# Four-layer block on one core: a reordered opening, last rows by quarters, and constant products ahead of the turning of X

## The edit

1. In the opening the angles leave DVE's queue; DVE begins with the sums. X's load is issued behind the landing of the third slot (`todo[2]`). ACT copies the identity into a new 128x128 tile `idle` and takes quarters 0 and 2 of the first norm (scale and copy), DVE scales 1 and 3; the projection's first products wait for two copies, of quarters 0 and 2.
2. The angles are worked out by DVE in its third piece of layer 0's projection, sine and cosine by ACT at the head of its fourth; the rotation on GpSimd waits for them.
3. The last slot of a rows phase is multiplied quarter by quarter, six products each; y is squared and summed by quarters, and in layers 2 and 3 DVE starts each quarter as soon as it is whole.
4. Between the last product and the turning of X, PE multiplies `idle` by itself, 28 times in layers 0 and 1 and 7 times in 2 and 3, into a bank that nobody reads.

```diff
+        idle = nc.alloc_sbuf_tensor_at("idle", [P, P], F32R, offset=stat_at + 4 * 384)
+        def idle_products(pe, n, bank):
+            for _ in range(n):
+                pe.matmul(PS[:, bank, 0:P], idle[:, :], idle[:, :], start=True, stop=True)
...
-        def norm_of(l, half, updated, banks=(1, 2, 3, 4)):
+        def norm_of(l, half, updated, banks=(1, 2, 3, 4), taken=(0, 1, 2, 3)):
-            state["h_hi"] = [hd.at(3 + k // 4) for k in range(KD)]
+            place = [taken.index(u) + 1 for u in range(4)]
+            state["hi_of"] = [[hd.at(max(place[2 * m + k // 4], place[k // 4])) for k in range(KD)] for m in range(TT)]
...
+            def act_scale_first(act, shifts):
+                act.wait_ge(*shifts)
+                for n, u in enumerate((0, 2)):
+                    act_scaled(act, u)
+                    take_hi(act, u, ta.at(n + 1))
+                for n, u in enumerate((1, 3)):
+                    take_hi(act, u, td.at(n + 1))
+            def dve_scale_first(dve):
+                dve_low(dve, 0)
+                dve_scale(dve, 1)
+                dve_low(dve, 2)
+                dve.wait_ge(*ld.at(1))
+                dve_scale(dve, 3)
+                for u in (1, 3):
+                    dve_low(dve, u)
...
 (start_phase)
-            norm = norm_of(0, 0, [x_in_sig.at(16)] * 4)
+            norm = norm_of(0, 0, [x_in_sig.at(16)] * 4, taken=(0, 2, 1, 3))
                 act.wait_ge(*cond_in.at(16))
-                act.dma_start(X[:, :, :], x_in).then_inc(*x_in_sig.dma())
                 act.activation(cond[:, 0, :], cond[:, 0, :], ACT.Silu).then_inc(*cond_ok.one())
-                act.wait_ge(*angles.at(1))
-                act.activation(rot[:, 0:2, :, :], rot[:, 2:4, :, :], ACT.Sin).then_inc(*sig("rotary_ready").one())
+                wait_slot(act, todo[2][1])
+                act.dma_start(X[:, :, :], x_in).then_inc(*x_in_sig.dma())
+                act.wait_ge(*inp.at(32))
+                act.activation(idle[:, :], ident, ACT.Copy)
-                norm[1][1](act)
+                norm[1][2](act, shifts.at(1))
...
 (rows_gemm_phase, last slot)
-                for m in range(TT):
+                for u, (m, side) in enumerate(QUARTERS):
                     for g in range(2):
                         for j, (x, w) in enumerate(pieces(a_hi, a_lo, w_hi, w_lo)):
-                            for side in range(2):
-                                mm = pe.matmul(PS[:, y_banks[2 * m + side], :], ...)
+                            mm = pe.matmul(PS[:, y_banks[u], :], ...)
-                    if m == 0:
+                    if u < 3:
                         mm.then_inc(*bd.one())
                 if norm:
+                    idle_products(pe, 28 if normed else 7, 0 if 0 not in y_banks else norm_banks[3])
                     norm[0](pe)
...
 (ACT, layers 0 and 1)
-                        act.activation(junk, PS[:, y_banks[2 * m]:y_banks[2 * m] + 2, :]..., ACT.Square, accum_out=sums[:, m:m + 1])
-                        act.activation(r[:, m:m + 1], sums[:, m:m + 1], ACT.Sqrt, bias=cst("eps"), scale=1.0 / D)
+                        act.activation(junk[:, u % 2, :], PS[:, y_banks[u], :], ACT.Square, accum_out=sums[:, u:u + 1])
+                        if side == 0:
+                            act.activation(first[:, m:m + 1], sums[:, u:u + 1], ACT.Identity, bias=cst("eps"), scale=1.0 / D)
+                        else:
+                            act.activation(r[:, m:m + 1], sums[:, u:u + 1], ACT.Sqrt, bias=first[:, m:m + 1], scale=1.0 / D)
 (DVE, layers 2 and 3)
-                    elif side == 0:
-                        wait_tokens(dve, m)
+                    elif not normed:
+                        wait_quarter(dve, u)
...
 (projection of layer 0, beside the products)
             def dve_beside(dve, order):
-                for _ in range(3):
-                    yield
+                yield
+                yield
+                if l == 0:
+                    rotary_angles(dve, order)
+                yield
             def act_beside(act):
                 for _ in range(3):
                     yield
+                if l == 0:
+                    act.wait_ge(*sig("angles_ready").at(1))
+                    act.activation(rot[:, 0:2, :, :], rot[:, 2:4, :, :], ACT.Sin).then_inc(*sig("rotary_ready").one())
             def rotation(pool, order):
+                if l == 0:
+                    pool.wait_ge(*sig("rotary_ready").at(1))
```

More of the change, by code:

```diff
@@ L788, in _ @@
                             norm[2][0](dve, order, m)
+                dve.tensor_copy(stat[:, 55:56], mods[:, 1, 0:1]).then_inc(*shifts.one())
                 for n in following:
                     split_lo(dve, n)
-                norm[2][1](dve, 0)
-                norm[2][2](dve)
+                norm[2][3](dve)
             close()
@@ L840, in rows_gemm_phase @@
             norm = norm_of(*next_norm, updated, norm_banks) if next_norm else None
[L841 to L842 removed]
+            junk, T = area(TEMP_AT, 2, WIDE), area(TEMP_AT + 1024, 2, WIDE)
+            sums, first, r = stat[:, 56:60], stat[:, 60:62], stat[:, 52:54]
             last = len(slots) - 1
@@ L904, in _ @@
                 if normed:
-                    for m in range(TT):
-                        wait_tokens(act, m)
-                        act.activation(junk, PS[:, y_banks[2 * m]:y_banks[2 * m] + 2, :].rearrange("p b c -> p (b c)"), ACT.Square,
-                                       accum_out=sums[:, m:m + 1]).then_inc(*ysq.one())
-                        act.wait_ge(*ysq.at(m + 1))
-                        act.activation(r[:, m:m + 1], sums[:, m:m + 1], ACT.Sqrt, bias=cst("eps"), scale=1.0 / D).then_inc(*yrt.one())
+                    for u, (m, side) in enumerate(QUARTERS):
+                        wait_quarter(act, u)
+                        act.activation(junk[:, u % 2, :], PS[:, y_banks[u], :], ACT.Square, accum_out=sums[:, u:u + 1]).then_inc(*ysq.one())
+                        act.wait_ge(*ysq.at(u + 1))
+                        if side == 0:
+                            act.activation(first[:, m:m + 1], sums[:, u:u + 1], ACT.Identity, bias=cst("eps"),
+                                           scale=1.0 / D).then_inc(*yhalf.one())
+                        else:
+                            act.wait_ge(*yhalf.at(m + 1))
+                            act.activation(r[:, m:m + 1], sums[:, u:u + 1], ACT.Sqrt, bias=first[:, m:m + 1],
+                                           scale=1.0 / D).then_inc(*yrt.one())
                 if norm:
```

107 lines of the change are left out of this document (54 added, 53 removed).

## What the kernel has to compute

```python
mod = silu(c) @ w_mod[l] + b_mod[l]
sh1, sc1, gt1, sh2, sc2, gt2 = split(mod, 6)
h = rms_norm(x, g0) * (1 + sc1) + sh1
x = x + gt1 * rms_norm(mixer(h) @ w_o, g1)
h = rms_norm(x, g2) * (1 + sc2) + sh2
x = x + gt2 * rms_norm(act(h @ w_up) @ w_down, g3)
```

## Baseline

| what | value |
|---|---|
| median of 3 runs | 1532.19 us |
| the profiled execution's own time | 1532.16 us |
| its span | 1530.4 us |
| PE busy | 1438.1 us (94%) |
| DVE busy | 1086.0 us (71%) |
| ACT busy | 755.3 us (49%) |
| mean granted clock of PE | 0.979 |

### Profiler output for the unedited kernel

The page is one execution under the profiler, slowest core; times in us unless marked ns, Lnnn a source line. Parts: engine busy times, 40 slices in busy tenths (PEclk is TensorE's granted clock), DMA queues, the critical chain, the costliest instruction groups (busy, mean ns, idle before and its releaser), DMA issues.

```text
span 1530.4 us, 24329 instructions
## 1 busy us (share of the span) xinstructions
PE 1438.1 (94%) x10096; PEld 1329.2 (87%) x10096; DVE 1086.0 (71%) x1447; ACT 755.3 (49%) x1060; POOL 404.1 (26%) x391
## 2 busy tenths in 40 slices
PE   1999899998999899998998898999989999999998
PEld 1988799976998799876998888999889998799986
DVE  7777887799567687799676567776478677565644
ACT  3546465434656465434775346343364344544432
POOL 0121220397121020496000321101439222220022
PEclk9999799999999799999999999999999999999999
DMA  9773669798352469798342025776557556455650
GB/s 391 291 306 116 229 254 347 286 348 333 110 193 85 175 261 346 297 348 301 138 165 97 1 98 203 296 289 257 192 188 280 227 214 220 152 203 211 230 196 28
DMA packets 49501, 340.69 MB, mean 223 GB/s; under 512 B 6640, under 2 KB 7024, under 8 KB 9072
## 3 DMA queue, kind: packets, MB, share of 16 engines
q1 hardware_dynamic: 46224, 333.04, 58.5%
q10 hardware_dynamic: 3168, 6.10, 1.1%
HBM read 338.04 MB, written 1.08 MB: 222 GB/s over the span
## 4 chain that ended last, share of the span: by engine, by line
PE 73%; DVE 12%; POOL 9%; issue 3%; ACT 2%; DMA 0%; POOLq 0%; ACTq 0%; DVEq 0%
PE PS L552 48%; PE PS L824 14%; POOL acts_hi_lo L806 5%; POOL acts_hi_lo L808 4%; DVE ring L458 2%; DVE weights_hi_lo L447 2%; PE PS L874 2%; DVE spare L709 1%; DVE X L944 1%; PE PS L664 1%; PE PS L2409 1%; DVE arena L943 1%; PE PS L1485 1%; PE PS L2070 1%; PE PS L2085 1%
## 5 line engine op out<-in xcount | busy, mean ns | idle before, releaser
L447 DVE TENSOR_TENSOR weights_hi_lo<-ring,weights_hi_lo 128x1024 fp32r<-128x1024 f32 x426 | 550.4, 1314 | 274.7 <-ACT weights_hi_lo L438 273.4
L438 ACT ACTIVATE weights_hi_lo<-ring 128x1024 fp32r<-128x1024 f32 x426 | 444.8, 1058 | 493.5 <-PE PS L552 279.3
L552 PE MATMUL PS<-hi,weights_hi_lo 128*128 128x256 f32 x3456 | 551.5, 281 | 12.4 <-ACT hi L683 11.9
L552 PEld LDWEIGHTS PS<-hi,weights_hi_lo 128*128 128x128 f32 x3456 | 470.2, 189 | 14.6 <-issue 13.7
L824 PE MATMUL PS<-weights_hi_lo,acts_hi_lo 128*128 128x512 f32 x1584 | 377.6, 399 | 3.8 <-DVE weights_hi_lo L447 2.3
L824 PEld LDWEIGHTS PS<-weights_hi_lo,acts_hi_lo 128*128 128x128 f32 x1584 | 298.4, 189 | 77.3 <-issue 3.7
L552 PE MATMUL PS<-lo,weights_hi_lo 128*128 128x256 f32 x1728 | 345.6, 281 | 0.0
L806 POOL CAST acts_hi_lo<-arena 128x256 fp32r<-128x256 f32 x142 | 132.4, 933 | 795.1 <-PE PS L824 437.6
L552 PEld LDWEIGHTS PS<-lo,weights_hi_lo 128*128 128x128 f32 x1728 | 265.5, 189 | 0.8
L458 DVE CUSTOM_DVE_ANT_0 ring<-ring,cond 128x1024 f32<-128x1024 f32 x192 | 253.2, 1357 | 0.0
L808 POOL TENSOR_TENSOR acts_hi_lo<-arena,acts_hi_lo 128x256 fp32r<-128x256 f32 x142 | 170.1, 1198 | 11.3
(11 more groups left out here) (358 smaller groups left out, 1077.5 us busy)
## 6 DMA issues: line engine op xcount, KB each, us to landing
ring<-in_stream_dram SPq DMA_DIRECT2D x313, 1024.0 KB, 4.9
gate_row<-gate_rows_dram ACTq DMA_DIRECT2D x8, 512.0 KB, 3.8
constS<-in_const_dram SPq DMA_DIRECT2D x1, 1856.0 KB, 8.6
cond<-in_rows_dram SPq DMA_DIRECT2D x2, 512.0 KB, 5.2
X<-in_x_dram ACTq DMA_DIRECT2D x1, 1024.0 KB, 11.4
smallS<-in_small_dram SPq DMA_DIRECT2D x1, 883.0 KB, 12.5
out_dram<-X SPq DMA_DIRECT2D x2, 256.0 KB, 2.0
out_dram<-X ACTq DMA_DIRECT2D x2, 256.0 KB, 2.0
```

Of the source, the lines that this page charges most:

```text
L438: act.activation(wsp[:, g % 2, 0, at:at + HALF], ring[:, n % RING, at:at + HALF], ACT.Copy).then_inc(*ready.one())
L447: dve.tensor_tensor(wsp[:, g % 2, 1, at:at + HALF], ring[:, n % RING, at:at + HALF], wsp[:, g % 2, 0, at:at + HALF].bitcast(F32), ALU.subt ...
L552: mm = pe.matmul(o, lhs, rhs, start=k + g + j == 0, stop=k == KD - 1 and j == 2, skip_group_check=True)
```

## On the chip

Faster: a run takes 0.68% less time than it did.

The changed kernel takes 1521.94 us, the median of 7 runs (1518.82 to 1525.31), beside 1531.07 us for the kernel before (7 runs, 1529.53 to 1533.25). The medians lie 9.1 us apart. The ratio estimated from all these runs is 0.9932 with a 95% interval of 0.9919 to 0.9944, so the kernel is faster by 0.6 to 0.8%. The forecast was 1519.7, with a range of 1516 to 1526.

A forecast was written before the change was run, and what follows sets the result against it. PE, busy 94% of the span, was taken as the bound, with gains only where it stands still. Opening 3.4, layers 0 and 1 5.5, layers 2 and 3 2.3, very end 1.3: 1532.2 - 12.5 = 1519.7 us, range 1516 to 1526.

The forecast's parts named there:

- Opening, PE's start: Start of layer 0's projection: PE's first product comes at 36.9 instead of 39.62, 2.7 us earlier.
- The work behind that start: Opening: the remaining subtraction, scaling and copy end at 39.5 instead of near 41.6, 2.1 us earlier.
- Opening, the angles moved: Layer 0's projection: DVE's wait before the gate covers the angles' 4.14 us; gain 2.1 to 3.4 us, 3.4 taken.
- rival 2: Projection: angles not covered, full DVE hands on the delay, opening brings nothing; gain 9.1 us, 1523.1; chance 0.10.
- Quarters, layers 0 and 1: Ends of rows phases: squaring a quarter takes 0.73 us instead of 1.15 for a tile, saving 0.42 us through to `turning`.
- Constant products: Ends in layers 0 and 1: 28 fillers at 0.118 us fit the gap and hold PE's clock; 5.5 us.
- Rivals 1, 3 and 4: Clock falls: 1524.8, chance 0.15; fillers take two pairs each: 1532.3, chance 0.07; fillers do not overlap: 1537.5, chance 0.05.
- rival 1: Ends of rows phases: remaining gaps suffice for the clock to fall; gain only 7.4 us, 1524.8; chance 0.15.
- Layers 2 and 3: Three ends: DVE's 0.55 us wait goes, 1.65 us, plus 0.66 from fillers at layer 3's out; 2.3 us.
- The very end: Last phase: DVE finishes 4.2 us instead of 5.5 after 1522.43 by working on quarters; 1.3 us.

The follow-up runs named there:

- the repeats: The changed kernel run again twice with nothing altered, five runs each: medians 1522.2 and 1522.0 us, ratios to the kernel before 0.9933 and 0.9920.
- the tile-by-tile kernel: Changed kernel with the last rows slot multiplied, squared and summed by whole tiles as before, constant products and new opening kept: median 1524.46 us, ratio 0.9943.

## Afterwards

### Why the prediction was right, and where it was wrong

- **Opening, PE's start.** Right: 36.92 against 36.9, and 36.85 and 36.60 in the repeats. "The work behind that start" was also earlier, as forecast.
- **Opening, the angles moved.** This is the step that failed: "this chain gains between 2.1 and 3.4 us", of which I took 3.4. It gained 1.0. The term that was mis-sized is the angles' duration. The 4.14 us were taken from a place where GpSimd stood still; beside GpSimd the angles took 6.1 and the sums behind them 1.0 us more, 3.0 in all, and DVE came to the gate at 58.99 instead of 56.6. With GpSimd held back it came at 55.45, so the rest of that sum was, if anything, too careful. Two more things came otherwise, but did not set the gate. The angles held up PE's fourth slot by 3.08 us, as the prediction itself had named ("ACT's exponentials and PE's fourth slot wait behind them") and left without a price; one place later in the queue that wait is gone, and the gate still starts when DVE is through. And the clock that I took to hold in the first slot held there in the first profile and fell in both repeats; behind the new wait it was low in all three (59.5 to 62.9 in the first). The gate started without a wait in all three, at 58.83 to 59.16. The sentence that the prediction would be wrong "if PE waits in the projection for splits behind the angles" named the right place; rival 2 had DVE's full queue as the limit, though not all of the gain was lost, and it had no term for the longer angles either.
- **Quarters, layers 0 and 1.** Right: 0.43 us at each end against 0.42.
- **Constant products.** Right: 0.116 us each (3.24 / 28) against 0.118, clock 1.00 at all four ends in three profiles, and DVE's scaling 4.76 us behind the last product against 4.8. The four ends gained 1.29, 1.30, 1.17 and 1.97, 5.7 us against 5.5, with the 1.7 of the quarters in both. Rivals 1, 3 and 4 fall. The runs without the products and with half of them show that they are what holds the clock in layers 0 and 1. The Trainium skill ("TensorE: Matmul & The Clock Gate", section "A second HAM failure mode: psum-queue depth-cycling") reports of another kernel that short idles between groups of products made the clock swing, which is the way of rival 1. The trace agrees in part: behind waits of 0.43 to 1.19 us the clock held at every end, and behind 2 us, with half of the products, it fell at three of four.
- **Layers 2 and 3.** The term was a little too small: 0.72 us an end instead of 0.55, with layer 3's out 1.37; 2.8 us against 2.3. DVE is also ready 0.08 us earlier (3.33 instead of 3.25 ahead of the end of the last product), and its third quarter, which before had to wait for the last product of all, follows the second 0.07 sooner. The 0.66 at layer 3's out came, but not by the constant products: without them the clock held there as well.
- **The very end.** Right: 1.33 us against 1.3.
- **Sum.** By rows 1.0 + 5.7 + 2.8 + 1.3 = 10.8, and 1532.2 - 10.8 = 1521.4; the measured median is 1521.94. The forecast was 2.2 us too low: 2.4 from the opening, less 0.7 that the seven ends gave more; the other 0.5 is within the scatter. So is the distance between the rows' 10.8 and the 9.1 of the medians: in the two repeats, against the kernel before at their side, the medians lie 10.3 and 11.9 apart. That the median came so near is in part luck, as an opening too high by 2.4 and ends too low by 0.7 lean against each other.

The first profile alone would have misled: it is 13.3 us shorter than the one before. Of that, 10.8 are the terms above, 1.5 more were won up to layer 0's last product of out, where in this execution the clock held behind 36.9 and 82 us, and 1.0 is the sum of the up phases' paces, two of them shorter and one longer than before.

### What to carry to other kernels

A step moved ahead of a wait in a queue is covered only as far as the queue, with the step in it, still reaches the wait early, and its duration must be read where the same neighbours work: here 4.1 us became 6.1 beside GpSimd, the sums behind it grew by 1.0, and DVE came too late for its wait. What stands between the step and the wait is held up as well (PE's fourth slot). Idle time elsewhere in the same queue (the opening's waits for the DMA) may take the step at a smaller price: here DVE lost nothing, and PE's start came 0.5 us later. Constant products that keep an idle TensorE busy pay where PE's restart is on the path and the idle time is long; count how many fit, because those beyond the room are paid almost in full (2.43 of 2.53 us at each end here).

### What was not expected of the hardware

- DVE's smallest operations, of 0.17 us, take 0.58 to 0.89 us beside GpSimd in the first profile (one took 1.54 in the second) and end 0.03 to 0.04 us behind its operation. GpSimd pays as well: its four operations of L1114 take 2.95 us with the angles one place later, 3.90 in the first profile and 4.87 when held back, each time beside other work of DVE.
- The same up phase runs at one of two paces at whole clock, 123.8 or 125.2 us by the 704 products shown, in different executions of one kernel; the cause is open.
- In layer 1's mixer PE is busy almost without a gap for 42 us and its granted clock is still 0.50 for 13.6 of them in ten of the fourteen profiles (498.60 to 512.20 in the one of 1525.67 us) and for 10.2 in one, and in three it is not, among them that of the tile-by-tile kernel, whose stretch is 6.3 us shorter. What decides it was not tried; it is as large as most of the gains here.
- Idle time alone did not decide the clock. In the changed kernel's opening it held behind 2.82 us in the first profile and fell behind 1.73 in the second; with half of the constant products it fell behind 2 us at three ends and held at one.
